# The attention's last steps reordered, and the up projection fed by halves

### Which function is being tuned?

```python
o_nsa = g[..., 0:1] * o_cmp + g[..., 1:2] * o_sel + g[..., 2:3] * o_win   # attention, gated
o_gla, gla_s = gla_chunked(gq, gk, gv, log_a, gla_s0)                     # gated linear attention
o_gla = rms_norm(o_gla, p['gla_norm_g']) * jax.nn.silu(g_r...)            # head norm
a = o_nsa.reshape(B, T, NSA_HEADS * HEAD_DIM) @ p['w_nsa_up']             # up projection, attention half
c = o_gla.reshape(B, T, GLA_HEADS * GLA_DV) @ p['w_gla_up']               # up projection, GLA half
m_a, m_c = jnp.split(mg, 2, axis=-1)
y = (jax.nn.sigmoid(m_a) * a + jax.nn.sigmoid(m_c) * c) @ p['w_out']      # merge, output projection
h = layer_norm(DN_ALPHA * h + y, p['ln1_g'], p['ln1_b'])
```

### Which lines change?

Four things change together, in both layers.

- In the loop's step 7, VectorE copies the probability tiles 12 and 13 before the maxima of units 14 and 15. TensorE computes the samples' GLA output before the gate chunk, transposes the probability tiles 14 and 15 in the same step, and does the GLA values of the second half last. The values of unit pair 7 come before the sum of head norm 1. ScalarE and VectorE are put in the same order.
- The first up projection tile is taken in the order `up0, up2, up1, up3`: both attention halves, with the sum of head norm 2 between them, then the wait for the last head norm, then both GLA halves.
- The up projection's evictions have four buffers where they had two.
- The first output pair goes to the `o` banks and not to the `acc` banks.

```diff
+UP_AT = (0, 2, 1, 3) + tuple(range(4, 16))
+RMS_AT = (0, 1, 2)
 acc_plan:
-                + [f"up{i}" for i in range(16)] + [f"out{i}" for i in range(8)]
+                + [f"up{i}" for i in UP_AT] + [f"out{i}" for i in range(2, 8)]
 t_plan:
-              + ["pt10", "pt11", "U10", "SU3"] + ["pt12", "pt13", "U11", "gost"] + ["pt14", "pt15", "m1_2", "m1_3"])
+              + ["pt10", "pt11", "U10", "SU3"] + ["pt12", "pt13", "pt14", "pt15", "U11", "gost"] + ["m1_2", "m1_3"])
 o_plan:
-    "o4", "o5", "o6", "gos", "go10", "go11", "o7", "m1_0", "m1_1"]
+    "o4", "o5", "gos", "o6", "go10", "go11", "o7", "out0", "out1", "m1_0", "m1_1"]
-        upb = qT[:, 0:2, :]
+        upb = qT[:, 0:4, :]
 TensorE, attention loop:
-                    if k >= 1:
+                    if 1 <= k < 8:
                         prob_tr(2 * k - 2)
                         prob_tr(2 * k - 1)
+                    if k == 7:
+                        sample_output()
+                    if k < 8:
+                        gate_chunk(2 * k + 14 if k < 7 else 27)
                     if k == 5:
                         compressed_tr(1)
-                    if k < 8:
-                        gate_chunk(2 * k + 14 if k < 7 else 27)
+                        head_squares(0)
                     if 1 <= k < 8:
                         values(k - 1)
...
                     elif k == 7:
-                        sample_output()
-                        gla_values(1)
+                        prob_tr(14)
+                        prob_tr(15)
                         gla_update(1, 1)
                         sample_output_tr()
+                        gla_values(1)
                     elif k == 8:
+                        values(7)
                         head_squares(1)
-                        values(7)
...
-                head_squares(2)
                 wait(ob.done, ob.emptied(l, "o7"))
-                wait(og_d.sem, og_d.at(l, 3))
                 w = tile_in(T_UP)
                 for n in range(2):
                     chunk(f"up{2 * n}", w, n, lambda k: onT[:, k, :], kn=4)
+                    if n == 0:
+                        head_squares(2)
+                wait(og_d.sem, og_d.at(l, 3))
+                for n in range(2):
                     chunk(f"up{2 * n + 1}", lambda k, n: w(4 + k, n), n, lambda k: ogT[:, k, :], kn=4)
...
-                        split_pair(["out0", "out1"], w, hi, lo, lambda k: wait(m_lo_d.sem, m_lo_d.at(l, k + 1)))
+                        split_pair(["out0", "out1"], w, hi, lo, lambda k: wait(m_lo_d.sem, m_lo_d.at(l, k + 1)), bk=ob)
 ScalarE, step 7 and 8 and the up projection:
+                    if k == 7:
+                        sample_outputs()
                     if k < 8:
                         gate_sigmoid(2 * k + 2 if k < 7 else 15)
...
                     elif k == 7:
-                        sample_outputs()
                         rms_squares(1)
                     elif k == 8:
+                        pair_out(7)
                         rms_scale(1)
                         rms_squares(2)
-                        pair_out(7)
...
-                for i in range(16):
-                    if i >= 2:
-                        act.wait_ge(up_m.sem, up_m.at(l, i // 2))
-                    evac(f"up{i}", upb[:, i % 2, :])
+                for i in UP_AT:
+                    if i >= 4:
+                        act.wait_ge(up_m.sem, up_m.at(l, i // 2 - 1))
+                    evac(f"up{i}", upb[:, i % 4, :])
 VectorE, attention loop:
                 for k in range(9):
+                    if k == 7:
+                        prob_in(12)
+                        prob_in(13)
                     if k < 8:
                         unit_max(2 * k)
                         unit_max(2 * k + 1)
-                    if k >= 1:
+                    if k >= 1 and k != 7:
                         prob_in(2 * k - 2)
                         prob_in(2 * k - 1)
...
-                    elif k == 7:
+                    elif k == 8:
                         state(1, 1)
                         sample_outputs_in()
-                    elif k == 8:
                         head_norm(1)
```

More of the change, by code:

```diff
@@ L143, in build @@
               + ["pt4", "pt5", "sot", "U00", "U01", "SU0"] + ["pt6", "pt7", "aft1", "SU1"] + ["pt8", "pt9", "pc10", "pc11", "gA10", "gA11", "SU2"]
[1 row of a table removed]
[1 row of a table added]
     sc_plan = (["ssc0", "ssc1", "hidk", "hidv", "csc00", "csc01", "csc10", "csc11", "ssc2"] + [f"sc{u}" for u in range(4)] + ["gB0"] + [f"sc{u}" for u in range(4, 10)]
                + ["gB1", "sc10", "sc11", "rms0"] + [f"sc{u}" for u in range(12, 16)] + ["rms1", "rms2"] + ["ln1m", "ln1v", "ln2m", "ln2v"])
-    o_plan = ["q0", "q1", "o0", "o1", "so", "o2", "o3", "go00", "go01", "o4", "o5", "o6", "gos", "go10", "go11", "o7", "m1_0", "m1_1"]
+    o_plan = ["q0", "q1", "o0", "o1", "so", "o2", "o3", "go00", "go01", "o4", "o5", "gos", "o6", "go10", "go11", "o7", "out0", "out1", "m1_0", "m1_1"]
     with ExitStack() as ctx:
@@ L420, in res_at @@
         def res_at(l, i, c):
-            return acc.done, acc.emptied(l, f"{('out', 'm2_')[i]}{c}")
+            bk = ob if (i, c) in ((0, 0), (0, 1)) else acc
+            return bk.done, bk.emptied(l, f"{('out', 'm2_')[i]}{c}")
         def raw_done(i, c):
@@ L447, in tile_used @@
                 return acc.ready, acc.filled(l, f"m2_{2 * cg + 1}")
+            if p == T_OUT:
+                return ob.ready, ob.filled(l, "out1")
             if p < T_KV or T_M1 <= p < T_M1 + 2:
@@ L1028, in head_squares @@
                 def head_squares(i):
-                    wait(r_sq.sem, r_sq.at(l, i + 1))
+                    wait(r_sq.sem, r_sq.at(l, RMS_AT.index(i) + 1))
                     n = 512 if i < 2 else 32
@@ L1146, in _ @@
                     elif k == 5:
-                        head_squares(0)
                         gla_scores(1)
@@ L1475, in rms_squares @@
                     if i > 0:
-                        act.wait_ge(sc.ready, sc.filled(l, f"rms{i - 1}"))
+                        act.wait_ge(sc.ready, sc.filled(l, f"rms{RMS_AT[RMS_AT.index(i) - 1]}"))
                     if i == 2:
@@ L1495, in rms_scale @@
                     if i > 0:
-                        act.wait_ge(og_d.sem, og_d.at(l, i))
+                        act.wait_ge(og_d.sem, og_d.at(l, RMS_AT.index(i)))
                     A_(rr[:, 0:n], sc.bank(f"rms{i}")[:, 0:n], ACT.Ln, scale=1.0 / DV, bias=epsc).then_inc(sc.done, 1)
@@ L2067, in head_norm @@
                         dve.wait_ge(ob.done, ob.emptied(l, f"go{i}1"))
-                    dve.wait_ge(r_rs.sem, r_rs.at(l, i + 1))
+                    dve.wait_ge(r_rs.sem, r_rs.at(l, RMS_AT.index(i) + 1))
                     o = ogT[:, :, c0:c0 + m]
@@ L2154, in _ @@
                         m = mgT[:, 8 * a + i, :]
-                        link(V.tensor_tensor(m, m, upb[:, a, :], ALU.mult))
+                        link(V.tensor_tensor(m, m, upb[:, (2 * i + a) % 4, :], ALU.mult))
                     V.tensor_tensor(mgT[:, i, :], mgT[:, i, :], mgT[:, 8 + i, :], ALU.add).then_inc(up_m.sem, 1)
@@ L2168, in residual @@
                         dve.wait_ge(h_ready.sem, h_ready.at(l, 9 + i))
-                    dve.wait_ge(acc.ready, acc.filled(l, name))
-                    V.scalar_tensor_tensor(hT[:, i, :], hT[:, i, :], ALPHA, acc.bank(name)[:, 0:NT], ALU.mult, ALU.add).then_inc(acc.done, 1)
+                    bk = ob if n == 0 and i < 2 else acc
+                    dve.wait_ge(bk.ready, bk.filled(l, name))
+                    V.scalar_tensor_tensor(hT[:, i, :], hT[:, i, :], ALPHA, bk.bank(name)[:, 0:NT], ALU.mult, ALU.add).then_inc(bk.done, 1)
                 def norm(i, vg, vb, first):
```

### What did one profiled run look like?

How to read it: one execution, slowest core, us unless ns; L and a number is a source line. 1 busy time by engine, 2 the same in 40 slices (tenths; PEclk the granted TensorE clock), 3 DMA queues, 4 the chain that set the end, 5 groups by cost and what they waited for, 6 DMA issues and landing times.

```text
span 993.7 us, 18747 instructions
## 1 busy us (share of the span) xinstructions
PE 925.0 (93%) x7523; PEld 860.8 (87%) x7523; DVE 676.1 (68%) x1304; ACT 498.7 (50%) x993; POOL 139.1 (14%) x202
## 2 busy tenths in 40 slices
PE   4999898988899999999999989999879999999996
PEld 3987787877799999999998778887769999999995
DVE  5567667777678887545587766866868689664444
ACT  5433335454556776444464333555446668563333
POOL 5011720000113000001140181100010400000110
PEclk9999998999999999999999999899999999999998
DMA  9879651233355556555887985222335545555531
GB/s 234 259 211 228 175 191 44 86 85 86 91 170 170 170 176 195 182 170 188 193 207 215 245 200 186 86 71 60 85 91 169 169 146 195 171 178 192 182 128 44
DMA packets 161016, 157.11 MB, mean 158 GB/s; under 512 B 21794, under 2 KB 155778, under 8 KB 160866
## 3 DMA queue, kind: packets, MB, share of 16 engines
q1 hardware_dynamic: 157730, 145.08, 50.4%
q0 software_dynamic: 3200, 10.83, 3.9%
HBM read 149.21 MB, written 9.24 MB: 159 GB/s over the span
## 4 chain that ended last, share of the span: by engine, by line
PE 70%; DVE 18%; ACT 4%; issue 3%; DMA 2%; SPq 2%; DVEq 0%; ACTq 0%
PE acc L742 17%; PE acc L743 17%; PE acc L744 16%; PE sc L888 3%; DVE wlo L1666 2%; PE acc L719 2%; PE tr L688 2%; DVE wlo L1738 2%; DVE st L1937 1%; PE sc L933 1%; PE acc L758 1%; DVE BIG L1839 1%; PE acc L760 1%; PE acc L759 1%; DMA BIG<-BIG 1%
## 5 line engine op out<-in xcount | busy, mean ns | idle before, releaser
L1666 DVE TENSOR_TENSOR wlo<-wt,whi 128x1024 fp32r<-128x1024 f32 x176 | 209.6, 1227 | 94.1 <-ACT whi L1236 92.7
L1236 ACT ACTIVATE whi<-wt 128x1024 fp32r<-128x1024 f32 x176 | 177.1, 1048 | 86.8 <-PE acc L744 76.4
L742 PE MATMUL acc<-big_parts,whi 128*128 128x264 f32 x704 | 200.7, 285 | 1.1 <-DVE wlo L1666 0.6
L743 PE MATMUL acc<-big_parts,whi 128*128 128x264 f32 x704 | 199.6, 284 | 0.0
L744 PE MATMUL acc<-big_parts,wlo 128*128 128x264 f32 x704 | 199.4, 283 | 0.0
L744 PE MATMUL acc<-x_parts,wlo 128*128 128x264 f32 x528 | 153.3, 290 | 0.0
L742 PEld LDWEIGHTS acc<-big_parts,whi 128*128 128x128 f32 x704 | 132.6, 188 | 2.4 <-DVE wlo L1666 1.5
L743 PEld LDWEIGHTS acc<-big_parts,whi 128*128 128x128 f32 x704 | 132.6, 188 | 0.1
L744 PEld LDWEIGHTS acc<-big_parts,wlo 128*128 128x128 f32 x704 | 132.1, 188 | 0.0
L742 PE MATMUL acc<-h_parts,whi 128*128 128x264 f32 x416 | 118.2, 284 | 0.4 <-ACT onT L1293 0.4
L743 PE MATMUL acc<-h_parts,whi 128*128 128x264 f32 x416 | 117.9, 283 | 0.0
(11 more groups left out here) (394 smaller groups left out, 1826.0 us busy)
## 6 DMA issues: line engine op xcount, KB each, us to landing
wt<-in_mlp_w SPq DMA_DIRECT2D x64, 1024.0 KB, 5.3
wt<-in_w_in SPq DMA_DIRECT2D x34, 1024.0 KB, 6.5
wt<-in_w_out SPq DMA_DIRECT2D x8, 1024.0 KB, 5.4
BIG<-in_cache_nsa_kv SPq DMA_DIRECT2D x24, 256.0 KB, 4.2
wt<-in_w_in SPq DMA_DIRECT2D x16, 256.0 KB, 4.8
wt<-in_w_nsa_up SPq DMA_DIRECT2D x16, 256.0 KB, 4.1
wt<-in_w_gla_up SPq DMA_DIRECT2D x8, 512.0 KB, 5.1
out_win_kv_sample<-in_cache_win_kv POOLq DMA_DIRECT2D x2, 2040.0 KB, 13.3
```

The source lines that it names most:

```text
L742: mm(bank[:, 0:NT], w[0](k0 + k, n), hi(k0 + k), start=(first and k == 0), stop=False)
L743: mm(bank[:, 0:NT], w[0](k0 + k, n), lo(k0 + k), start=False, stop=False)
L1236: A_(whi[hi_buf(t)][:, 4 * a:4 * a + 4, :], wt[slot_of(l, t)][:, 1024 * a:1024 * a + 1024].rearrange("p (k n) -> p k n", k=4), ACT.Copy).t ...
L1666: V.tensor_tensor(wlo[slot_of(l, t)][:, 4 * a:4 * a + 4, :], wt[slot_of(l, t)][:, 1024 * a:1024 * a + 1024].rearrange("p (k n) -> p k n", ...
```

### How fast was the old version?

| | |
|---|---|
| time, median of 3 (range) | 995.75 us (995.43 to 997.36) |
| profiled execution, its time and its span | 995.61 us, 993.7 us |
| TensorE matmul busy | 925.0 us (93%) |
| VectorE busy | 676.1 us (68%) |
| ScalarE busy | 498.7 us (50%) |
| mean granted clock of TensorE | 0.978 |
| chain that ended last, by engine | TensorE 70%, VectorE 18%, ScalarE 4% |

### Faster or slower?

Slower: a run takes 0.51% more time than it did.

The changed kernel takes 1002.92 us (median of 20 runs, 998.72 to 1006.73), the kernel before, run beside it, 996.88 us (994.57 to 1002.03). The ratio is 1.0051, 95% interval 1.0038 to 1.0065 (the two medians alone make 1.0061): slower, where a little faster was forecast, and outside the predicted range of 990.0 to 998.5 us.

The account below looks back on a forecast made before the run. TensorE was taken to set the time, with waits in its row. Per layer 0.74 us (output pair) + 0.6 (up projection) - 0.3 (clock) is about 1 us, 2 in all: 993.8 us, between 990.0 and 998.5.

Parts of the forecast that it names:

- The step that failed: Up projection, behind the new bank wait: the lower clock costs 0.3 to 0.9 us a layer.
- the wait ahead of the GLA chunks: Up projection: GLA chunks need banks that ScalarE empties only after copies and weight splits; a new wait of some 4 us.
- about half a chunk at the low clock: GLA chunks behind the new bank wait: the lower granted clock costs 0.3 to 0.9 us a layer.
- its sum: Per layer: 0.74 us (output pair) + 0.6 (up projection) - 0.3 (clock), about 1 us saved, 2 us in all.
- the GLA chunks start at 743.0 us: Up projection: third chunk at 743.0, fourth done at 746.4 against 747.1 before; 0.6 us a layer saved.
- its rival: Up projection: 4 us wait slows both GLA chunks by 1.75 us each; 2.2 us lost a layer, 1000 us; slower: 0.28.
- The output pair no longer waits for its bank: Output projection: its first pair no longer waits for the last up chunk's bank, saving 0.74 us a layer.
- The head norms do end about 1 us later: End of attention: GLA values come about 1 us later, so the head norms end about 1 us later too.
- off the path of the norms: Up projection: the two attention chunks run during the head norms; the first chunk's wait was 2.25 us before.

### Why was the prediction wrong?

The changed kernel takes 1002.92 us, 0.51% (0.38 to 0.65) more than before; 993.8 us, a little faster, was forecast.

**The main cause** is TensorE's clock behind two sparse stretches that the change makes. One is in step 5 of the attention loop. With the gate chunk of that step moved ahead of the transposes of the compressed probabilities, and nothing else changed, the kernel before becomes 0.59% slower (0.37 to 0.81), as much as by the whole change: TensorE waits where those dense matmuls used to stand, the granted clock falls, and from the scores of step 5 to those of step 6 it takes 17.95 us in place of 16.37. With this move alone a second loss of 1.6 us a layer follows in step 7, where a wait as long as before (1.60 us) now has a clock of 0.55 behind it and not 1.00; in the changed kernel such a loss stands in layer 2 alone. The other stretch is ahead of the two GLA chunks of the up projection, which wait 4.04 us for a bank. They then take 5.13 us in layer 1 and 6.22 us in layer 2, where 3.44 us is what they take at a clock of 1.00. With this wait removed from the changed kernel, by evicting two chunks earlier, it is 0.19% faster than before instead of 0.51% slower; with step 5 put back as well, 0.66% faster. What lengthens that wait is, as far as the runs tell, the new order of steps 7 and 8: with the up order alone changed it is 2.98 us, and the clock holds; with all changed but step 5 it is 4.04 us.

**That it is the clock and not the waiting** is shown by matmuls that nobody reads. Eight of them in the 4.04 us wait left the GLA chunks' start where it was against the first chunk, kept the granted clock at 1.00, and took the changed kernel from a ratio of 1.0051 to 0.9995. Six in the 2.93 us wait of step 5 brought the 17.95 us to 16.4 in both layers, and the ratio to 1.0008. The Trainium skill, in "TensorE: Matmul & The Clock Gate", section "Part 1: The HAM clock gate", says of this clock that "the default state is throttled, and activity releases the throttle". The trace agrees: 0.55 in the stretch behind the empty wait, 1.00 behind the filled one.

**The step that failed.** The prediction named the wait ahead of the GLA chunks ("some 4 us", measured 4.04) and the falling clock, but took only "about half a chunk at the low clock, 0.3 to 0.9 us a layer", and its sum used the 0.3. Measured, it was 1.7 us in layer 1 and 2.8 us in layer 2 (5.13 and 6.22 less 3.44). The wait itself was placed well. The prediction had the GLA chunks start at 743.0 us in the time of the kernel before and end 3.4 us later, at 746.4, which it set 0.6 us under the old 747.1 (its own figures make it 0.7). In layer 1 they start 24.52 us behind the scores of step 7; those scores stand at 718.52 us in the kernel before:

```profile
718.52 1.14 PE L933 MATMUL sc<-BIG 64*128 64x256 f32 x8
```

That is 743.04 us. (In layer 2 they start 1.6 us later, behind the low clock ahead of the first chunk.) It is the 3.4 us behind it that became 5.13 and 6.22. The prediction had the case with both chunks slowed as its rival, 3.5 us for the clock and 2.2 us lost a layer, 1000 us in all. That is the right mechanism, with the clock's price too high and the time still too low, since a term was missing in both: the gate chunk's move in step 5 stood in the diff (the list of changes ahead of the prediction does not name it), and the sum has nothing for it. It is 1.6 us a layer in that stretch.

**What was right.** The output pair no longer waits for its bank: 0.74 us became 0.16, and that part alone makes the kernel before 0.18% faster (0.02 to 0.35). The head norms do end about 1 us later: with the steps 7 and 8 alone changed, the up projection starts 0.99 us later. That microsecond then did more harm than was foreseen. With the up order alone changed, the bank wait is 2.98 us and the clock holds, so the kernel is as fast as before (0.9995); with all of the change the same wait is 4.04 us and the clock falls, and so it is with step 5 put back. The two attention chunks are indeed off the path of the norms: the first one starts 3.4 us sooner behind the scores of step 7 in layer 1, and 1.8 us sooner in layer 2, where the clock was already low in front of it (0.51 from 738.0 to 741.4 us).

**Where the gain went.** Added up by the start times of TensorE's rows in the two profiled executions, in us, layer 1 / layer 2: from the scores of step 5 to those of step 6 +1.6 / +1.6, from the scores of step 7 to the first up chunk -3.4 / -1.8, from there to the first split chunk +4.5 / +5.6, and the rest up to the third output chunk -0.7 / -0.9. That is +2.0 / +4.5, or 6.5 us together, against the 5.1 us of the ratio (0.51% of 996.88). One execution of each is no finer than that. So the earlier first chunk is real, but it is handed on to a bank wait that gives back all of it and the clock besides.

### What carries over to other kernels?

When a reordering takes work off a wait, look at which dense stretch of matmuls it takes away from between two waits: at TensorE a wait costs its length and, where the clock falls, the slower matmuls behind it as well. Before taking more products ahead, look at who empties their banks and what stands in front of that in the other engine's list; here two evictions moved by a few instructions turned a 0.51% loss into a gain. A few matmuls without a use in a suspected wait separate the clock from the wait in one run.

### What did the runs show of the hardware?

The same wait does not always lower the clock. The 2.38 us wait of step 5 left it at 1.00 in both layers of the kernel before, but with the same order of instructions the stretch took 17.90 us in one layer and 16.36 in the other of a single execution. Over all profiled executions the clock fell in step 5 in 5 of the 18 layers with the gate chunk between the waits (17.75 to 17.92 us), and in all 10 with the chunk moved and the wait left empty (17.95 to 19.53 us). So the move makes frequent what happens without it too. A wait of 2.98 us ahead of the GLA chunks left the clock at 1.00 in both layers, one of 4.04 us lowered it in both. The scatter of the times goes with the clock. In 104 executions of the kernel before, from 993.94 to 1003.98 us, the fastest quarter has a mean granted clock of 0.979 and the slowest quarter 0.975.

More work can take less time: eight more matmuls in a wait made the changed kernel 0.56% faster (0.9995 against 1.0051).
